# The second feed-forward in two phases, its down products as seven block products over pairs of rounds

## The edit

The second feed-forward no longer mixes up and down products. In the first phase all ten remaining rounds run their two quads one behind the other. The gated values of a round, taken as a 2x2 block (two groups of 128 features by two halves of 512 tokens), give seven operands for a seven-product scheme; ScalarE and VectorE split each into a high and a low part in one of two staging slots, and ScalarE issues its store to DRAM. In the second phase two rounds form a group (five groups, ten rounds; round 9 keeps the plain down product, which stands between the phases). A group's seven operands are loaded from DRAM in one of two buffers, and four units (256 output rows each) do seven block products of six matmuls each; GpSimd makes four sums of weight blocks and two low parts for each unit, and VectorE adds the products from PSUM to h in eight additions of 512 columns. The loops become unrolled code. The first feed-forward stays as it is.

The diff, cut to its core:

```diff
 EBANK = [(5, 2), (0, 6)]
+QROLES = [(0, 1, 2, 3, 4), (5, 0, 2, 1, 4), (3, 5, 2, 0, 4), (1, 3, 2, 5, 4)]
+PLAIN = (0, 1, 2, 4)
+PLAIN_AT = 9
+SPLIT_ROUNDS = [0, 1, 2, 3, 4, 5, 6, 7, 8, 10]
+GOPS = 7
+B11, T1, T4, T2, B21, B22, T3 = range(GOPS)
+SPLITS = [B11, T1, T3, B22, T2, B21, T4]
+DGROUPS = len(SPLIT_ROUNDS) // 2
+DUNITS = 4 * DGROUPS
+DW = 1792
+W11, W21, W12, W22, WS3, WS2, WS4 = (0, 256), (128, 256), (512, 256), (640, 256), (1024, 128), (1280, 128), (1536, 128)
+DOWN_ORDER = [(B11, W11, 1, True), (T1, W21, 2, True), (T4, W22, 3, True), (T2, WS2, 1, False),
+              (B21, W12, 0, True), (B22, WS4, 2, False), (T3, WS3, 1, False)]
+DBANK = [(0, 1, 2, 7), (3, 4, 5, 6)]
+def loads_of(slot, k):
...
+        gop = nc.dram_tensor("g_operands", (P, DGROUPS, GOPS, 2, 2, 512), F32, kind="Internal").ap()
...
+            even_group = sb("even_group", [P, GOPS, 2, 2, 512], F32R, st)
+            down_hi1 = sb("down_hi1", [P, DW], F32R, st)
...
+                    odd_group = sb("odd_group", [P, GOPS, 2, 2, 512], F32R, st2)
+                    down_raw = [sb("down_raw0", [P, DW], F32, st2), sb("down_raw1", [P, DW], F32, st2)]
+                    down_hi0 = sb("down_hi0", [P, DW], F32R, st2)
+                    down_lo0 = sb("down_lo0", [P, DW], F32R, st2)
...
+            first_stage = gls[:, :, :].rearrange("p s (x c) -> p s x c", x=2)
+            ats = [at1, at1_odd]
+            groups = [even_group, odd_group]
+            down_hi, down_lo = [down_hi0, down_hi1], [down_lo0, down_lo1]
...
+        def piece(t, s):
+            b, c = ((0, 0), (0, 0), (0, 1), (1, 1), (1, 1), (1, 0), (1, 0))[s]
+            return t[:, b, 512 * c:512 * c + 512]
+        def staged(p, s):
+            i = GOPS * p + s
+            stage = first_stage if p < len(SPLIT_ROUNDS) - 1 else last_stage
+            return stage[:, i % 2, 0, :], stage[:, i % 2, 1, :], stage[:, i % 2, :, :].bitcast(F32), s_gsp[i % 2], i // 2
+        def gs_before(p):
+            return ROWS_MADE + GOPS * p + (2 if p == len(SPLIT_ROUNDS) - 1 else 0)
...
+                def fetch_phased():
+                    for k in range(QUADS):
+                        rnd, q, n = 1 + k // 2, k % 2, us + 7 * (k - 1)
+                        r = QROLES[k % 4]
+                        def up(slot, b, j):
+                            sp.dma_start(rb[1][slot].rearrange("p (k c) -> p k c", c=P),
+                                         w[q][:, 4 * j:4 * j + 4, 2 * P * rnd + P * b:2 * P * rnd + P * b + P]
+                                         ).then_inc(s_xr[slot], 16)
+                        sp.wait_ge(s_wrd, n if k else us - 1)
+                        up(r[A22], 1, 1)
+                        sp.wait_ge(s_wrd, n + 2 if k else us)
+                        up(r[A11], 0, 0)
+                        if k:
+                            sp.wait_ge(s_wrd, n + 4)
+                        else:
+                            sp.wait_ge(s_tl, 6)
+                        up(r[A21], 1, 0)
+                        if k:
+                            sp.wait_ge(s_wrd, n + 7)
+                        up(r[A12], 0, 1)
+                    for d, need in enumerate((7 * (QUADS - 1), 7 * (QUADS - 1) + 2, 7 * (QUADS - 1) + 4,
+                                              7 * (QUADS - 1) + 5)):
+                        down(PLAIN[d], us + need, PLAIN_AT, 0, d)
+                    def operand(q, j):
+                        sp.wait_ge(*operand_loaded(j, q - 1))
+                        sp.dma_start(groups[q % 2][:, j, :, :, :].bitcast(F32), gop[:, q, j, :, :, :]
+                                     ).then_inc(operand_loaded(j, q)[0], 16)
+                    def weights(e):
+                        q, d = divmod(e, 4)
+                        r0, r1 = SPLIT_ROUNDS[2 * q], SPLIT_ROUNDS[2 * q + 1]
+                        for b in range(2):
+                            c0, step = 2 * r0 + b, 2 * (r1 - r0)
+                            sp.dma_start(down_raw[e % 2][:, 512 * b:512 * b + 512].rearrange("p (r c) -> p r c", r=2),
+                                         w_2[1][:, c0:c0 + step + 1:step, 2 * P * d:2 * P * d + 2 * P]
+                                         ).then_inc(s_raw[e % 2], 16)
+                    for stored in s_gsp:
+                        sp.wait_ge(stored, 16 * GOPS)
+                    sp.wait_ge(s_un, U_PLAIN - 2)
+                    for j in (B11, T1, B22):
+                        operand(0, j)
+                    sp.wait_ge(s_un, U_PLAIN)
+                    weights(0)
+                    for j in (T4, T2, B21, T3):
+                        operand(0, j)
+                    weights(1)
+                    for e in (2, 3):
+                        sp.wait_ge(s_wrd, U_DOWN + 2 * (e - 1))
+                        weights(e)
+                    for q in range(1, DGROUPS):
+                        sp.wait_ge(s_un, U_DOWN + 28 * (q - 1))
+                        for stored in s_gsp:
+                            sp.wait_ge(stored, 16 * 5 * GOPS)
+                        for j in range(GOPS):
+                            operand(q, j)
+                        for e in range(4 * q, 4 * q + 4):
+                            sp.wait_ge(s_wrd, U_DOWN + 2 * (e - 1))
+                            weights(e)
...
+                def phased():
+                    sums = SUMS * (ITS + 1)
+                    for k in range(QUADS):
+                        r = QROLES[k % 4]
+                        quad(7 * k + 1, 0, 0, sums + 4 * k, r, 16 * (LOADS[r[A21]] + loads_of(r[A21], k)),
+                             16 * (LOADS[r[A11]] + loads_of(r[A11], k)))
+                    for d in range(4):
+                        lo(7 * QUADS + 1 + d, 0, PLAIN[d])
+                    for e in range(DUNITS):
+                        b, c = e % 2, 2 * sums + 4 * e
+                        raw_, hi_, lo_ = down_raw[b], down_hi[b], down_lo[b]
+                        def at_(o):
+                            if o[1] == P:
+                                return raw_[:, o[0]:o[0] + 2 * P].rearrange("p (r c) -> p r c", c=P)
+                            return raw_[:, o[0] // 512 * 512:o[0] // 512 * 512 + 512].rearrange(
+                                "p (r c) -> p r c", r=2)[:, :, o[0] % 512:o[0] % 512 + P]
+                        def sum_(dst, x, y, op_, n):
+                            nc.gpsimd.tensor_tensor(at_(dst), at_(x), at_(y), op_).then_inc(s_wsum, 1)
+                            po.wait_ge(s_wsum, n)
+                        def lo_part(half):
+                            cols = slice(0, 1024) if half == 0 else slice(1024, DW)
+                            po.wait_ge(s_xhi, x + 7 * QUADS + 4 + 2 * e + half + 1)
+                            nc.gpsimd.tensor_tensor(lo_[:, cols], raw_[:, cols], hi_[:, cols].bitcast(F32),
+                                                    ALU.subtract).then_inc(s_wrd, 1)
+                        po.wait_ge(s_raw[b], 16 * R_DOWN + 32 * (e // 2 + 1))
+                        sum_(WS3, W11, W21, ALU.subtract, c + 1)
+                        sum_(W21, W21, W22, ALU.add, c + 2)
+                        sum_(WS2, W21, W11, ALU.subtract, c + 3)
+                        sum_(WS4, W12, WS2, ALU.subtract, c + 4)
+                        if e == 1:
+                            po.wait_ge(s_un, U_DOWN)
+                        lo_part(0)
+                        lo_part(1)
+                if l:
+                    phased()
+                    return
...
+                def down_unit(e):
+                    q, d = divmod(e, 4)
+                    b, n = e % 2, U_DOWN + 2 * e
+                    for i, (j, (w0, step), bank, start) in enumerate(DOWN_ORDER):
+                        if i == 0:
+                            pe.wait_ge(s_wrd, n + 1)
+                            if e >= 2:
+                                pe.wait_ge(s_ha, A_DOWN + 8 * (e - 1))
+                            else:
+                                pe.wait_ge(s_ha, A_DOWN - 1 + e)
+                        if i == 3:
+                            pe.wait_ge(s_wrd, n + 2)
+                            pe.wait_ge(s_ha, A_DOWN + 8 * e + 1)
+                        if i == 5:
+                            pe.wait_ge(s_ha, A_DOWN + 8 * e + 2)
+                        if i == 6:
+                            pe.wait_ge(s_ha, A_DOWN + 8 * e + 4)
+                        if d == 0:
+                            pe.wait_ge(*operand_loaded(j, q))
+                        for r in range(2):
+                            cols = slice(w0 + step * r, w0 + step * r + P)
+                            a, c = down_hi[b][:, cols], down_lo[b][:, cols]
+                            for ti, (w, x) in enumerate(((a, 0), (a, 1), (c, 0))):
+                                mm = nc.tensor.matmul(PS[:, DBANK[b][bank], :], w, groups[q % 2][:, j, r, x, :],
+                                                      start=(start and r == 0 and ti == 0),
```

(167 more changed lines are left out.)

142 lines of the change are left out of this document (130 added, 12 removed).

## The program it belongs to

```python
D_MODEL = 1024
FFN_HIDDEN = 2816

def swiglu(h, w1, w3, w2):
    return (jax.nn.silu(h @ w1) * (h @ w3)) @ w2

def reference(...):
    ...
    for i in range(DEPTH):
        u = rmsnorm(h, norm_mix[i])
        if kind == 0:
            mix = neighbourhood_attention(u, ...)
        elif kind == 1:
            mix = gqa_attention(u, ...)
        ...
        h = h + mix
        h = h + swiglu(rmsnorm(h, norm_ffn[i]), ffn_w1[i], ffn_w3[i], ffn_w2[i])
    return rmsnorm(h, norm_final)[:, N_META:]
```

## Baseline

| | before |
|---|---|
| median of three runs | 2717.14 us |
| profiled execution, its own time | 2718.44 us |
| its span | 2716.6 us |
| mean granted TensorE clock | 0.995 |
| busy: TensorE | 2666.6 us (98%) |
| busy: VectorE | 1505.6 us (55%) |
| busy: ScalarE | 946.0 us (35%) |
| busy: GpSimd | 1540.1 us (57%) |
| mean DMA rate | 60 GB/s |

### Profiler output for the unedited kernel

One profiled execution on the slowest core, in us unless ns is written; L12 is line 12 of the kernel. 1 busy time (PEld: TensorE's weight loads), 2 busy tenths in 40 slices (PEclk: granted clock), 3 DMA queues, 4 the chain that ended last, 5 costly groups with the idle time before them and its releaser, 6 DMA issues.

```text
span 2716.6 us, 39841 instructions
## 1 busy us (share of the span) xinstructions
PE 2666.6 (98%) x14623; PEld 2201.1 (81%) x14623; DVE 1505.6 (55%) x1963; ACT 946.0 (35%) x1630; POOL 1540.1 (57%) x1291
## 2 busy tenths in 40 slices
PE   8999999999999999999999999999999999999998
PEld 7888888799999999999877545555677888888887
DVE  5444444447444444444778866767357445545545
ACT  4333334414222222223322556555233222222234
POOL 4665565446655555567344657665446556655571
PEclk9999999999999999999999999999999999999999
DMA  8122121511111111111243000001211111111111
GB/s 228 61 62 61 58 61 61 201 52 55 55 49 50 50 46 46 46 46 59 91 93 67 20 1 16 16 1 62 91 47 55 51 53 50 53 55 58 50 55 66
DMA packets 200468, 163.06 MB, mean 60 GB/s; under 512 B 19816, under 2 KB 182032, under 8 KB 200352
## 3 DMA queue, kind: packets, MB, share of 16 engines
q1 hardware_dynamic: 193728, 139.83, 17.7%
q10 hardware_dynamic: 6624, 21.68, 2.0%
HBM read 131.70 MB, written 24.51 MB: 57 GB/s over the span
## 4 chain that ended last, share of the span: by engine, by line
PE 90%; DVE 5%; issue 2%; POOL 1%; ACT 1%; DMA 1%; SPq 0%; ACTq 0%; POOLq 0%; DVEq 0%
PE PS L1018 29%; PE PS L1075 17%; PE PS L947 12%; PE PS L1220 9%; PE PS L1498 6%; PE PS L1512 5%; PE PS L1272 2%; PE PS L1308 2%; PE PS L1438 2%; PE PS L1248 2%; DVE ssq L2080 1%; PE PS L1381 1%; PE PS L1286 1%; PE PS L1446 1%; PE PS L1456 1%
## 5 line engine op out<-in xcount | busy, mean ns | idle before, releaser
L725 POOL TENSOR_TENSOR wl<-upraw,wh 128x512 fp32r<-128x512 f32 x212 | 285.8, 1350 | 270.6 <-ACT wh L1634 270.1
L699 POOL TENSOR_TENSOR wh<-wraw,ones 128x512 fp32r<-128x512 f32 x120 | 142.3, 1186 | 374.5 <-PE PS L947 201.9
L2140 DVE TENSOR_TENSOR h<-PS,h 128x1044 f32<-128x1044 f32 (+1 forms) x176 | 217.0, 1233 | 197.3 <-PE PS L1075 197.2
L1634 ACT ACTIVATE wh<-upraw 128x512 fp32r<-128x512 f32 x212 | 133.7, 630 | 498.2 <-POOL upraw L719 172.3
L2006 ACT ACTIVATE pf<-PS 128x512 f32<-128x512 f32 (+1 forms) x288 | 170.0, 595 | 160.8 <-PE PS L1498 159.6
L2600 DVE TENSOR_REDUCE nmx<-PS 128x1 fp32r<-128x1044 f32 x128 | 156.8, 1228 | 101.0 <-PE PS L1438 101.0
L702 POOL TENSOR_TENSOR wl<-wraw,wh 128x512 fp32r<-128x512 f32 x120 | 190.8, 1590 | 9.4
L725 POOL TENSOR_TENSOR wl<-wraw,wh 128x512 fp32r<-128x512 f32 x74 | 101.1, 1366 | 129.8 <-ACT wh L1634 128.2
L888 POOL TENSOR_TENSOR accp<-accp,pf 128x1024 f32<-128x1024 f32 x64 | 152.7, 2386 | 18.1 <-ACT pf L2006 17.0
L1869 ACT ACTIVATE pt<-PS 128x512 f32<-128x512 f32 x128 | 75.9, 593 | 233.4 <-PE PS L1272 226.8
L1018 PE MATMUL PS<-uh,wh 128*128 128x512 f32 (+1 forms) x400 | 152.1, 380 | 4.2 <-POOL wl L725 4.2
(11 more groups left out here) (345 smaller groups left out, 7225.8 us busy)
## 6 DMA issues: line engine op xcount, KB each, us to landing
upraw<-in_ffn_w SPq DMA_DIRECT2D x166, 256.0 KB, 2.8
wraw<-in_ffn_w SPq DMA_DIRECT2D x98, 256.0 KB, 2.8
wraw<-in_a_w_qkv SPq DMA_DIRECT2D x48, 256.0 KB, 2.8
biasb<-bias_shifts SPq DMA_DIRECT2D x128, 72.0 KB, 2.6
h_spill<-h ACTq DMA_DIRECT2D x16, 522.0 KB, 4.2
h<-h_spill ACTq DMA_DIRECT2D x8, 522.0 KB, 7.5
h<-h_spill SPq DMA_DIRECT2D x8, 522.0 KB, 6.7
xt<-in_x SPq DMA_DIRECT2D x16, 256.0 KB, 7.6
```

What stands on the lines that cost most here:

```text
L725: nc.gpsimd.tensor_tensor(wlr[l][slot], rb[l][r], whr[l][slot].bitcast(F32), ALU.subtract).then_inc(s_wrd, 1)
L2140: nc.vector.tensor_tensor(out_, x, y, op_).then_inc(sem_, 1)
```

## Measured

Change in run time: +1.2%.

The kernel after the change takes 2752.61 us (median of four runs, 2749.88 to 2754.34) beside 2717.28 us for the kernel before on the same chip: the ratio is 1.0125, with a 95% interval of 1.0113 to 1.0138. It is slower by 35 us where 14 us less were forecast. The profiled execution took 2749.88 us, the lowest of the four, and its span is 2748.1 us.

The account below looks back on a forecast made before the run. The prediction took TensorE to bound the second feed-forward, so time goes by matmuls and new gaps. From 2717 us it took 27 off for matmuls, added 10 for waiting and 3 for the turn: 2703 us, range 2690 to 2717.

Parts of the forecast that it names:

- The matmuls saved give 27 us: Second feed-forward: down products of ten rounds fall from 960 to 840 matmuls; 120 fewer at 227 ns save 27 us.
- GpSimd has 30 of 38 us, so it keeps up; VectorE has 27: Up-phase round of 168 matmuls, 38 us on TensorE: GpSimd needs 30 us and keeps up, VectorE about 27 us.
- One microsecond of waiting a round, 10 us: Up phase: operand work between PSUM reads leaves the seventh product about 1 us spare; waiting 1 us a round, 10 us.
- The chain named as the way to the slower side: Up phase: store, ScalarE copy, VectorE low part overrun, GpSimd slows; 3 us a round, 2722 us; slower had chance 0.10.
- The turn costs 3 us: Between up and down phases: first operands and the addition of the first plain unit cost 3 us.
- In the down phase no wait: Down phase, per unit: TensorE needs 9.5 us, GpSimd about 7, VectorE's eight additions 5.5, so TensorE never waits.
- The end as before: End of the second feed-forward, after the down phase: claimed to stay as before, with no term in the sum.

## Looking back

### Why the prediction was wrong

The main cause of the measured outcome is that VectorE operations with both inputs in SBUF and GpSimd operations hold each other up, and that the change packs both into rounds of 38 us of TensorE work (168 matmuls) where they had 60 us (264 matmuls). In the trace of the kernel after, a VectorE operation of 512 columns with both inputs in SBUF took 0.69 us when it began ahead of GpSimd's and 1.76 us in the median when it began while one ran, and GpSimd's went from 1.29 us to 1.57 us in the mean. With the eleven VectorE operations a round that make the operands of the new down products reading one tile instead of two, and everything else in place, the kernel took 2712.9 us, 0.24% under the kernel before instead of 1.25% over it, and the up phase fell from 431.4 to 392.5 us. With GpSimd's weight sums made on 8 of 512 columns instead, it took 2713.3 us. The kernel after took 2752.6 us, on the side to which the forecast gave a chance of 0.10.

- "The matmuls saved give 27 us" was right: 120 matmuls went, at 227 ns each, and TensorE bounds the down phase.
- "GpSimd has 30 of 38 us, so it keeps up; VectorE has 27" is the step that failed. The two loads were held against TensorE's time one by one. They had to be added where they exclude each other: an estimated 42.6 us a round, against 38.1 us on TensorE. The profile before already had the sign: the same VectorE subtraction or product of 512 columns stood at 0.69 us with one input in PSUM and at 1.67 us with both in SBUF. The forecast took these as a spread of costs from 0.7 to 1.7 us and left it at that. Its 27 us for VectorE also lie at the low end of its own terms: with a round before of 60 us and not 57 us, they come to 25 to 36 us. VectorE measured 32 to 34 us a round, and alone that would still have fitted.
- "One microsecond of waiting a round, 10 us" was that step's number. The up phase (the ten rounds of gate and up products) took 50.0 us over its matmuls. Of these, 38.9 us went when the operand operations read one tile; the other 11.1 us compare with 10.4 us that the whole stage had over its matmuls before.
- The chain named as the way to the slower side, store, then copy on ScalarE, then low part on VectorE, with GpSimd slowed, had the right engines and a wrong first link: in the up phase of the kernel after ScalarE waited 7.0 us for stores, and 79.6 us for VectorE's sums. Its 3 us a round (which give 2723 us by its own terms, not 2722 us) were 5, and the seventh block product of a quad was indeed the one that waited most (16.7 of 31.6 us of idle TensorE in this phase, in nine waits). Moving the operand work behind the reads of PSUM that release that product made the kernel slower, 2785.1 us, because the wait moved to the weights' low parts.
- "The turn costs 3 us" (from the up phase over the one plain down product to the new down products) was mis-sized: 15.3 us over its matmuls, 9.0 us of idle TensorE and 6.0 us of matmuls at a lower clock, 0.82 in the mean. The plain additions stand on VectorE behind low parts whose ScalarE copies wait for stores, and the stores took 8.8 and 6.3 us while the first operands were loading (364 GB/s). With the additions put ahead of those low parts, the turn fell from 37.1 to 23.8 us, 2.0 us over its matmuls. But the kernel did not gain (2753.2 us), since the down phase then reached the weights that come with 7 MB of operand loads before they had landed, and took 216.2 instead of 196.4 us. With the weights issued in another queue it took 202.1 us and the kernel 2746.1 us: the first weights of a pair then landed after 5.7 to 14.6 instead of 17.6 to 18.8 us, though others still took up to 15.7 us beside the operand loads.
- "In the down phase no wait" held: 5.7 us over its matmuls in 196.4 us. It held also because the phase began late: started 13.3 us earlier, it took 19.8 us more.
- "The end as before" missed by 1.4 us.

The sum as measured: 27.2 us less for the matmuls, 38.9 us that went when the operand operations read one tile (with the other two-input operations still in place), 0.7 us more of the rest of the up phase, 15.3 us in the turn, 5.7 us in the down phase, 1.4 us at the end, and 3.3 us less before the stage began (it varies by as much between runs), together 31.5 us more in the span (2716.6 to 2748.1 us). What stays open is how the 38.9 us divide: with one-input operations made as long as 1.22 us the up phase took 407.4 us, so 14.9 us go with the mere length on VectorE, and the other 24.0 us with GpSimd being held and with sums that are 0.3 us shorter in that run.

### What to carry to other kernels

Before a change takes slack from a stage, add the VectorE operations with two SBUF inputs to GpSimd's operations, at their undisturbed durations, and hold the sum, not each engine, against the bounding engine's new time: here 42.6 us (an estimate) against 38.1 us, and the rounds took 43.1 us in the mean. A group whose mean is far above that of an equally wide one with an input in PSUM is the sign that the two collide. Where in-order queues pass work round between three engines, a moved wait turns up elsewhere: count the work first, and keep small loads whose issue waits for a slot out of the queue of bulk loads that could go earlier. A queue of their own doesn't spare them the bulk loads: 256 KB that landed in about 3 us alone still took up to 15.7 us beside seven loads of 1 MB.

### What the runs showed of the hardware that was not expected

- Which of the two began first decided who waited. In seven rounds of the kernel after, VectorE operations of 512 columns with both inputs in SBUF took at most 0.69 us when they began ahead of GpSimd's, and up to 1.78 us when they began while one ran, ending 0.53 to 0.56 us after it in the 15 cases with a single GpSimd operation beside them. With one input in PSUM they took 0.67 to 0.69 us in 91 of 91 cases.
- VectorE reductions with one SBUF input took 671 to 689 ns in 99 of 99 cases, beside GpSimd operations of 1.44 us.
- Relief of either engine was enough: giving the operand operations of VectorE one input in place of two, or all but emptying 8 of GpSimd's 22 operations a round, gave 2712.9 and 2713.3 us. Both left TensorE as the bound, so this doesn't compare the two reliefs.
- A lower clock on TensorE cost nothing where it was not the bound: of eight stretches of a round each in the up phase, the four at a clock of 1.00 took 43.0 to 44.3 us, the four at 0.96 42.6 to 43.6 us. In the turn, where TensorE was the bound again after its waits, a clock of 0.82 cost 6.0 us.
